# Whole gate and up matrices, with 16 neighbouring channels a partition, in one mixture-of-experts decoder layer

## What was changed

Partition p now holds the 16 channels 16 p to 16 p + 15. A whole gate or up matrix is then one run of 32 KB a partition, as the down matrix was before, and a half (channels 16 p + 8 q to 16 p + 8 q + 7) is a run of 16 KB out of every 32 KB. `gather` and the load of `LSB` follow that order.

For experts 3 to 30 kind 0 is now the whole gate matrix and kind 1 the whole up matrix, each one DMA of 4 MB (`load_gate`, `load_up`) in place of two of 2 MB. `load_up(e)` waits for the whole of gate and up of e-1 (`released` = `GU`); for expert 3 it waits for the first half of expert 2, as before. `gate_up_whole` waits for both matrices and multiplies all 16 channel blocks in one go, 32 matmuls (64 in the profile), and counts `gu_used` by 4 at its end. In `ahead` it stands where the second half stood; the first half of item i+3 that stood near its end is gone, and so is the first half of item 3 ahead of the loop. The first loads of item 31 wait for the whole of item 30. Experts 0, 1, 2 and 31 come and are multiplied in halves as before.

```diff
-    gate_w = w_expert_gate.rearrange("l e (j p k) h -> p (l e) j (k h)", p=P, k=KQ)
-    up_w = w_expert_up.rearrange("l e (j p k) h -> p (l e) j (k h)", p=P, k=KQ)
+    gate_w = w_expert_gate.rearrange("l e (p k) h -> p (l e) (k h)", p=P)
+    up_w = w_expert_up.rearrange("l e (p k) h -> p (l e) (k h)", p=P)
...
-        def load_first(item, k):
+        def load_matrix(w, item, q):
+
+            sp.dma_start(W[q][:].rearrange("p u n -> p (u n)"), w[:, bass.ds(item, 1), :]
+                         .rearrange("p e n -> p (e n)")).then_inc(w_landed[q][0], 16)
+
+        def load_gate(item, k):
 
             sp.wait_ge(d_used, item * 2 - 2)
-            for c in range(2):
-                load_block(0, k, item, c)
-
-        def load_second(item, k):
-
-            sp.wait_ge(gu_used, item * GU + 2)
-            for c in range(2):
-                load_block(1, k, item, c)
+            load_matrix(gate_w, item, place(0, k) % PAIRS)
+
+        def load_up(item, k, released):
+
+            sp.wait_ge(gu_used, item * GU + released)
+            load_matrix(up_w, item, place(1, k) % PAIRS)
...
-        load_first(3, 3)
-        load_second(3, 3)
+        load_gate(3, 3)
+        load_up(3, 3, 2)
...
-                load_first(i * PAIRS + k, k)
-                load_second(i * PAIRS + k, k)
+                load_gate(i * PAIRS + k, k)
+                load_up(i * PAIRS + k, k, GU)
                 load_down(i * PAIRS + (k - 1), (k - 1) % PAIRS)
...
-        sp.wait_ge(gu_used, (NE - 1) * GU + 2)
+        sp.wait_ge(gu_used, NE * GU)
         for c in range(2):
             load_last(0, NE - 1, c)
-        sp.wait_ge(gu_used, NE * GU)
...
-                channels = ZN[:, t].rearrange("p (j c h k) -> p j h c k", j=QS, h=QD // QS, k=KQ * QS // QD)
+                channels = ZN[:, t].rearrange("p (c m k) -> p m c k", c=P, m=QD)
...
+        def gate_up_whole(item, k4):
+
+            pe.wait_ge(xe_stored, item * QS + QS)
+            pairs = [place(kind, k4) % PAIRS for kind in range(2)]
+            for kind in range(2):
+                pe.wait_ge(w_landed[pairs[kind]][0], item * 12 + (16 * loads_until(kind, k4, (0, 1, 2)) - 12 * k4))
+            for k in range(KD):
+                for m in range(2):
+                    c0 = (2 * (k % 2) + m) * ROWS
+                    mm = pe.matmul(PS[c0:c0 + ROWS, GU_BANK], take(k4 % 2)[:, k, 0:ROWS],
+                                   W[pairs[m]][:].rearrange("p u n -> p (u n)")[:, k * HID:(k + 1) * HID],
+                                   start=k < 2, stop=k >= KD - 2)
+            mm.then_inc(gu_used, GU)
...
-        pe.wait_ge(h_ready, 3)
-        gate_up(3, 3, 0, take(1))
         turn_hidden(2)
...
             spread_rows(i, 0)
             gather(i + 3)
-            gate_up(i + 2, k2, 1, take(k % 2))
+            gate_up_whole(i + 2, (k + 2) % PAIRS)
             turn_rows(i + 3)
-            down(i + 1, k1, range(KH))
+            down(i + 1, (k + 1) % PAIRS, range(KH))
+            pe.wait_ge(h_ready, i + 3)
             spread_rows(i, 1)
-            if not isinstance(i, int):
-                pe.wait_ge(h_ready, i + 3)
-                gate_up(i + 3, k3, 0, take((k + 1) % 2))
-                turn_hidden(i + 2)
+            turn_hidden(i + 2)
```

More of the change, by code:

```diff
@@ L189 @@
                   if LAST_PLACES.get((kind, e), place(kind, e) % PAIRS) == q
-                  and (c == 0 or kind < 2 or e >= NE - 3)) for c in range(2)] for q in range(PAIRS)]
+                  and (c == 0 or (kind < 2 and not WHOLE <= e < NE - 1)
+                      or (kind == 2 and e >= NE - 3))) for c in range(2)] for q in range(PAIRS)]
 EARLY = {14: (2, 0, 0), 30: (0, 0, 0)}
@@ L647, in _, with half_rows @@
                             sp.dma_start(CST[:, C_FIRST:C_END], consts[:, C_FIRST:C_END]).then_inc(m_landed, 16)
+        def half_rows(w, expert, half):
+            return w[:, expert, half * KQ * HID:(half + 1) * KQ * HID]
         def load_block(kind, k, expert, c):
@@ L751, in _ @@
         sp.wait_ge(lo_done, T4 + RING)
-        sp.dma_start(W11[:], gate_w[:, 1, 1, 0:2 * HID]).then_inc(part_landed, 16)
+        second = [half_rows(w, 1, 1) for w in (gate_w, up_w)]
+        sp.dma_start(W11[:], second[0][:, 0:2 * HID]).then_inc(part_landed, 16)
         sp.wait_ge(lg_sums, 4 * TOK)
@@ L763, in _ @@
             if part < 3:
-                sp.dma_start(W[q][:, 0, at_p], gate_w[:, 1, 1, (2 * part + 2) * HID:(2 * part + 4) * HID]).then_inc(
+                sp.dma_start(W[q][:, 0, at_p], second[0][:, (2 * part + 2) * HID:(2 * part + 4) * HID]).then_inc(
                     (part_landed, part_landed, w_landed[q][0])[part], 16)
-            sp.dma_start(W[q][:, 1, at_p], up_w[:, 1, 1, at_p]).then_inc(
+            sp.dma_start(W[q][:, 1, at_p], second[1][:, at_p]).then_inc(
                 w_landed[q][1] if part == 3 else part_landed, 16)
@@ L828, in _ @@
                         for c in range(2):
-                            sp.dma_start(W[MORE_PAIRS[kind]][:, c], (gate_w, up_w)[c][:, bass.ds(expert, 1), kind, :]
+                            half = slice(kind * KQ * HID, (kind + 1) * KQ * HID)
+                            sp.dma_start(W[MORE_PAIRS[kind]][:, c], (gate_w, up_w)[c][:, bass.ds(expert, 1), half]
                                          .rearrange("p e n -> p (e n)")).then_inc(w_landed[MORE_PAIRS[kind]][c], 16)
@@ L1403, in _ @@
             ahead(i, i % PAIRS)
-            pe.wait_ge(h_ready, i + 3)
-            gate_up(i + 3, (i + 3) % PAIRS, 0, take((i + 1) % 2))
-            turn_hidden(i + 2)
         spread_rows(NE - 4, 0)
         gather(NE - 1)
-        gate_up(NE - 2, 2, 1, take(0))
+        gate_up_whole(NE - 2, 2)
         turn_rows(NE - 1)
```

23 lines of the change are left out of this document (10 added, 13 removed).

## What the kernel has to compute

```python
def expert_block(args):
    xb, e = args
    hid = jax.nn.silu(xb @ w_gate[e]) * (xb @ w_up[e])
    return hid @ w_down[e]
```

## The kernel as it stood

| | |
|---|---|
| time, median of 3 runs | 2064.89 us (2063.41 to 2065.16) |
| profiled execution, span from first to last instruction | 2058.1 us |
| TensorE busy in the span | 1766.7 us (86%) |
| VectorE, ScalarE busy | 994.9 us (48%), 757.1 us (37%) |
| DMA | 615.07 MB, mean 299 GB/s |
| mean granted TensorE clock | 0.928 |

### Profiler output for the unedited kernel

The page is one execution under the profiler, slowest core; times in us unless marked ns, Lnnn a source line. Parts: engine busy times, 40 slices in busy tenths (PEclk is TensorE's granted clock), DMA queues, the critical chain, the costliest instruction groups (busy, mean ns, idle before and its releaser), DMA issues.

```text
span 2058.1 us, 25311 instructions
## 1 busy us (share of the span) xinstructions
PE 1766.7 (86%) x9868; PEld 1141.9 (55%) x9868; DVE 994.9 (48%) x1469; ACT 757.1 (37%) x1321; POOL 15.3 (1%) x34
## 2 busy tenths in 40 slices
PE   9999999999999999999999986666566666666667
PEld 7888888888888888888888541111112111111222
DVE  5454454555444444566565564334433433343357
ACT  5444444344444444354443422222222222222221
POOL 0000000000000000000000000000000000000000
PEclk9999999999999999999999988887888888887888
DMA  7556655455556555467677999999999999999998
GB/s 247 194 175 189 199 175 176 150 184 187 191 181 194 172 185 178 155 188 238 218 279 287 381 428 425 429 431 429 427 430 433 430 426 429 431 430 427 430 428 367
DMA packets 139042, 615.07 MB, mean 299 GB/s; under 512 B 14228, under 2 KB 14900, under 8 KB 117840
## 3 DMA queue, kind: packets, MB, share of 16 engines
q1 hardware_dynamic: 138240, 611.75, 77.5%
q0 software_dynamic: 720, 2.18, 0.6%
HBM read 609.61 MB, written 2.36 MB: 297 GB/s over the span
## 4 chain that ended last, share of the span: by engine, by line
PE 54%; DMA 33%; issue 10%; DVE 2%; ACT 0%; SPq 0%; DVEq 0%; POOL 0%; POOLq 0%
DMA W<-in_w_expert_up_dram 21%; PE PS L593 14%; PE PS L595 14%; PE PS L594 14%; DMA W<-in_w_expert_down_dram 11%; PE PS L1173 5%; PE PS L1224 2%; PE PS L962 1%; PE PS L1314 0%; PE PS L1129 0%; DVE ZACC L2234 0%; PE PS L1052 0%; DMA VC<-VS 0%; PE PS L1295 0%; PE PS L939 0%
## 5 line engine op out<-in xcount | busy, mean ns | idle before, releaser
L570 DVE TENSOR_TENSOR WL<-RAW,WH 128x1024 fp32r<-128x1024 f32 x384 | 457.4, 1221 | 403.9 <-ACT WH L566 402.5
L566 ACT ACTIVATE WH<-RAW 128x1024 fp32r<-128x1024 f32 x384 | 394.5, 1058 | 261.6 <-PE PS L595 199.8
L593 PE MATMUL PS<-WH,XH 128*128 128x512 f32 x1216 | 480.0, 395 | 0.1
L595 PE MATMUL PS<-WH,XL 128*128 128x512 f32 x1216 | 474.0, 390 | 0.0
L594 PE MATMUL PS<-WL,XH 128*128 128x512 f32 x1216 | 473.3, 389 | 0.0
L1173 PE MATMUL PS<-W,XE 128*32 128x512 f32 x2016 | 277.3, 698 | 135.0 <-DMA W<-in_w_expert_up_dram 133.6
L2234 DVE TENSOR_TENSOR ZACC<-PS,ZACC 128x1024 f32<-128x1024 f32 x124 | 146.0, 1219 | 294.3 <-PE PS L1295 294.3
L1224 PE MATMUL PS<-W,HT 128*32 128x512 f32 x992 | 171.0, 851 | 135.7 <-DMA W<-in_w_expert_down_dram 135.7
L593 PEld LDWEIGHTS PS<-WH,XH 128*128 128x128 f32 x1216 | 228.3, 188 | 49.3 <-issue 1.7
L595 PEld LDWEIGHTS PS<-WH,XL 128*128 128x128 f32 x1216 | 228.2, 188 | 48.3
L594 PEld LDWEIGHTS PS<-WL,XH 128*128 128x128 f32 x1216 | 228.6, 188 | 45.8
(11 more groups left out here) (333 smaller groups left out, 1472.7 us busy)
## 6 DMA issues: line engine op xcount, KB each, us to landing
RAW<-in_w_in_dram SPq DMA_DIRECT2D x304, 512.0 KB, 4.5
W<-in_w_expert_gate_dram SPq DMA_DIRECT2D x61, 2048.0 KB, 28.6
W<-in_w_expert_up_dram SPq DMA_DIRECT2D x61, 2048.0 KB, 33.0
W<-in_w_expert_down_dram SPq DMA_DIRECT2D x28, 4096.0 KB, 35.2
RAW<-in_w_branch_ret_dram SPq DMA_DIRECT2D x32, 512.0 KB, 5.2
RAW<-in_w_out_dram SPq DMA_DIRECT2D x32, 512.0 KB, 6.0
W<-in_w_expert_down_dram SPq DMA_DIRECT2D x7, 2048.0 KB, 30.4
RAW<-in_w_branch_attn_dram SPq DMA_DIRECT2D x16, 512.0 KB, 5.3
```

What stands on the lines that cost most here:

```text
L566: act.activation(WH[:, i % RING], RAW[:, i % RING], ACT.Copy).then_inc(hi_done, 1)
L570: dve.tensor_tensor(WL[:, i % RING], RAW[:, i % RING], WH[:, i % RING].bitcast(F32), ALU.subtract).then_inc(lo_done, 1)
L593: pe.matmul(PS[:, bank + t], hs, wh, start=first and j == 0, stop=False)
L595: mm = pe.matmul(PS[:, bank + t], ls, wh, start=False, stop=end)
```

## Measured

New time over old: 1.0021, so close to no change.

The changed kernel takes 2066.54 us (median of 18 runs, 2064.52 to 2068.70), the kernel before 2062.43 us (18 runs, 2059.88 to 2065.16): ratio 1.0021, 95% interval 1.0014 to 1.0027. It is slower by 0.2%, 4.1 us. The three runs shown at first had a median of 2064.89 for the kernel before, 2.5 us above that of all 18. The profiled execution of the changed kernel took 2068.42 us, 1.9 above its median, with a span of 2066.6; its distance to the span of before, 2058.1, is 8.5 us, twice that of the medians. So the two traces tell where time is lost, but their differences are larger than those of the kernels.

A forecast was written before the change was run, and what follows sets the result against it. DMA transfer rate was taken to bound mid-loop, engine work the end. Span 2058.1 - 4.5 (runs) + 5.5 (beginning) + 3.0 (end) = 2062.1, plus 6.8 around it 2068.9, told as 2069 us; range 2061 to 2072.5.

The forecast's parts named there:

- Step 1: Gate and up loads of experts 3 to 30: longer runs save 4.5 us, between 2.7 and 6.3.
- the longer run gives nothing: Rival on the loads: the fabric is full at 429 GB/s already, so no gain and 2073.4 us; chance 0.06.
- Step 2: Loop's beginning: up of expert 4 is issued later, the DMA queue runs dry, 5.5 us lost, between 4.2 and 7.2.
- 1.8 to 3.0: Loop's beginning: latency in us of a load that finds an empty queue, ahead of 9.77 us of transfer.
- neither end loses: Rival: item 3's gate and up end by 1224.8, 2063.4 us, chance 0.16; end absorbed too, 2060.4 us, chance 0.10.
- Step 3: Mid-loop: the whole product and later issues stay under cover of the transfers, so nothing is lost.
- TensorE as the bound: Rival mid-loop: slow bursts on TensorE lengthen each beat, 1 us in each of 27 making 2096 us; chance 0.04.
- at the lower level throughout: Mid-loop: gate and up of an item would take 12.4 us at the low clock, still leaving 4 us to spare.
- Step 4: Loop's end: all of item 30 is multiplied after its last load, `YH` of 29 comes later, 3.0 us lost.
- the end is absorbed: Rival: gaps of VectorE and ScalarE take up the end's loss, the beginning still loses, 2065.9 us; chance 0.12.
- 6.8 us lie around the span: Base: the median 2064.89 us against the profiled span 2058.1, added to the forecast span.
- the edge between no change and slower: Whole kernel: same was 2060.8 to 2069.0 us, forecast at its edge; chances same 0.48, slower 0.40, faster 0.12.

The follow-up runs named there:

- e5: The kernel before with only the new channel numbering, halves still loaded as runs of 16 KB; 2061.31 us, ratio 0.9994.
- e4: The changed kernel with each whole gate or up matrix loaded as two loads of 16 KB runs; 2070.30 us, ratio 1.0035.
- e3: The changed kernel with experts 3 and 30 both loaded and multiplied in halves again; 2058.05 us, ratio 0.9978.
- e1: The changed kernel with expert 3 alone back in halves; 2059.95 us, ratio 0.9985.
- e7: The changed kernel with experts 3, 29 and 30 in halves, 4 to 28 whole; 2057.72 us, ratio 0.9980.
- e11: The changed kernel with expert 3 in halves and unused matmuls (8 and 3) around the gather of expert 31, 30 whole; 2057.98 us, ratio 0.9982.
- e2: The changed kernel with expert 30 alone back in halves; 2064.78 us, ratio 1.0012.
- e6: The changed kernel with 6 unused matmuls on TensorE ahead of the loop, in its wait for ScalarE; 2065.50 us, ratio 1.0017.
- e9: The changed kernel with 4 unused matmuls on TensorE ahead of the loop, in its wait for ScalarE; 2063.71 us, ratio 1.0006.
- e12: The changed kernel, all its matrices whole, with 4 unused matmuls ahead of the loop and 8 and 3 near its end; 2063.44 us, ratio 1.0006.

## Looking back

### Why the prediction was right in its sum, and where its steps were off

*Step 1, the runs: right.* -4.5 was taken between 2.7 and 6.3. The beat fell from 29.33 (29.36 in e5) to 29.15, and 25 beats make 4.5 to 5.3 us; e4 less after is 3.8; e3 against before 4.4; "to 30" gives 3.8 (e4 less after) and 4.1 (means of before and e5, of e1, e3, e7 and e11). The rival "the longer run gives nothing" is out.

*Step 2, the head: right mechanism, too small.* +5.5 between 4.2 and 7.2; the runs say 6.6, the traces 7.1 by "to 30" and 7.7 by the two heads. On the clock of before, gate and up of 3 ended at 1232.12 - 1.66 = 1230.46, the upper end of my 1228.7 to 1230.4. I had let them start near 1221, with the gather done at 1.92 us; but the matmuls that stood ahead of the gather, after which the clock had risen, had moved away too, so it ran at the lower level, 3.64 us. I charged the lower clock to the product alone, not to what stands between. The landing, 12.5 us from the issue, was 9.77 + 2.7, inside my 1.8 to 3.0. The Trainium skill (DMA: Bandwidth & Descriptors, "Anatomy of one DMA — SWDGE (gpsimd) path") fits a load issued by GpSimd with 2.0 us and its bytes at 436 GB/s, an estimate of 11.6 us for 4 MB; this one, from SP's queue, took 12.5. The rival "neither end loses" failed where it said it would: on the clock of before the product started at 1222.57, not 3.4 us ahead of 1220.9.

*Step 3, mid-loop: right.* Products of 8.4 to 10 us, no second dip, a beat of 29.15 to 29.22 in all eleven kernels with long runs. The new numbering cost nothing (e5). The rival of TensorE as the bound is out: 67 us of 100, the clock 0.76. My 12.4 us "at the lower level throughout" was too short, since the clock rose during the 6.20 us it was made from (0.50 up to 1217 us, 1.00 from 1218.5, the product ending at 1218.13); nothing hung on it.

*Step 4, the end: too large by the runs, too small by the one trace, and its path misread.* +3.0; the profiled execution lost 4.1, the medians 1.8. The sum for the changed order held: the product took 9.08 us where I took 9.4, and `YH` of 29 came 7.57 us after it, as I had it.

```profile
2020.14 0.79 ACT L1685 ACTIVATE YH<-PS,W 128x512 fp32r<-128x512 f32 x1
```

What was wrong is what I set it against. I called the last DMA of the chain the second half of expert 30, but 1956.17 + 32.99 is 1989.16, the landing of its first half. From there the path of before runs through that first half, spreading, VectorE's row weights and only then to `YH` of 29. Here it is in before, then in e2:

```profile
1989.30 4.93 PE L1173 MATMUL PS<-W,XE 128*32 128x512 f32 x32 [2.72 <-DMA W<-in_w_expert_up_dram]
...
1992.19 6.15 PE L1193 MATMUL PS<-W,XE 128*32 128x512 f32 x32 [5.46 <-DMA W<-in_w_expert_up_dram]
```

So the halved order pays for the lower clock behind a wait too. In all five kernels that have it `YH` comes 9.0 us plus this product's time after T, the start on the last half of 30: 4.93 us in before, 5.03 in e7, 5.34 in e5, 5.89 in e3, 6.15 in e2, which makes 13.9 to 15.1. With 30 whole it is 7.57 us plus the product's time: 16.3 to 16.7 for a slow product (8.73 to 9.08), 14.6 for a fast one (7.07). My 59.0 was from the execution with the shortest first half of the five.

Of the 4.1 us between the two traces 2.7 are there at `YH`; another 1.1 are the first half of 31, 6.42 us for 5.34, whose clock I had taken to be the same. Kernels that halve expert 30 (before, e5, e3, e2, e7) show tails of 59.0, 60.3, 61.0, 61.3 and 60.2, mean 60.4. Kernels with it whole and no filler at the end (after, e1, e4, e6, e9) show 63.1, 61.4, 62.5, 61.4 and 60.7, mean 61.8. The difference of means is some 1.5. Within the whole ones the tail goes with two durations: 9.08 and 6.42 us (products of 30, first half of 31) give 63.1, 8.77 and 4.94 give 61.4, 7.07 and 5.34 give 60.7. Most of the loss is that the product, when slow, is on the path; whether it is slow differs between executions. The rival "the end is absorbed", put at 2065.9, lies 0.6 us from the measured time, but only by the base: from 2062.43 its terms give 2063.4.

*The base: wrong.* "6.8 us lie around the span" set one execution's span against another one's time. In the changed kernel the profiled execution took 2068.42 us with a span of 2066.6, 1.8 apart, and in the profiled executions of the experiments it is 1.8 to 2.2. The profile of before, 2058.1, was thus of an execution of about 2060, and 2064.89 the median of three runs that lie above most of the 18. The steps add up to +4.0 us; the change makes +4.1. By the runs it is -4.4 + 6.6 + 1.8 = +4.0, which adds up by construction, being differences of four kernels in a row: the head was short by 1.1 and the end long by 1.2, so part of the agreement is luck. The time, 2069, was 2.5 us above 2066.54, all of it from the base. I had put the forecast at the edge between no change and slower; the ratio of 1.0021 is at that edge, its interval on both sides of 0.2%.

### What to carry to other kernels

Joining two halves of a transfer can gain on every beat and still lose, because the buffer is then held until both halves are used: look for the one place where the queue runs dry because of it, and leave the work in halves there. Here e3_both_ends and e7_last_two (2058 us, ratio 0.998) keep the long runs for the middle and beat both kernels, as e11_halves_fill does. When a product moves, take the clock of everything behind the gap that it leaves, not of the product alone; and take the scatter of an end from several traces before charging 3 us to it. Follow the chain back to the load it names by its time: an order that looks free of a cost may pay the same one in another place.

### What the runs showed of the hardware

- 128 runs of 32 KB in place of 256 of 16 KB, in one load for two, save 0.15 to 0.21 us on the two matrices of a beat of 29.3 us, at 428 to 431 GB/s; a packet of 16 KB took 614.8 ns in the mean (e4), one of 32 KB 1216.8 (after).
- Eight unused instructions of 5.24 us in a wait of 5.46 changed a gather from 3.64 to 1.92 us and 64 matmuls from 7.89 to 7.05: the granted clock of the next stretch was 1.00 instead of 0.50 to 0.88. The Trainium skill (TensorE: Matmul & The Clock Gate, "Loop structure matters more than you think") tells that an engine waiting for DMA falls to the lower clock. Here the clock was 0.50 already ahead of the wait for ScalarE, which kept it there; mid-loop in the changed kernel it fell behind a wait of 4.14 us for VectorE, from 1.00 at the products with the down matrix (1285.30 us) to 0.50 at the gather (1296.25 us).
- The same 64 matmuls of item 30 took 7.07 us behind a wait of 2.51 us (e9), 8.77 behind 2.17 (e12) and 9.08 behind 1.16 (after). The length of the wait alone doesn't tell which clock is granted behind it. It isn't mere chance either: from item 5 on the products of the changed kernel took 9.91, 8.94, 9.72, 8.77, 9.59, 8.69, 9.47, 8.52, 9.35 and 8.44 us, two rows that take turns and each fall by 0.1 to 0.2 us. What decides stays open.
- The eleven kernels whose TensorE instructions are the same up to the norm's spreading (all but before, e4 and e5) reached it between 1191.8 and 1194.0 us, a spread above the 1.8 us that the end loses.
